# Two kinds of scan product in two PSUM banks, or one bank for one kind and two for the other

## The chip, the cores and the metric

The kernel runs on all 8 cores of one Trainium2 chip, the same program on each with other data. The metric is the device time of the slowest core in microseconds (us). Below, PE is TensorE, DVE is VectorE, ACT is ScalarE, POOL is GpSimd and SP is SyncE. PSUM, the memory that PE writes, is used here as eight banks of 2 KB for each of 128 partitions.

## The reference

A bidirectional encoder block over x of 4 x 4096 x 1024. What is computed, in short:

```
u = rms_norm(x); pool_x, pool_z, m_x, m_z = split(u @ w_in)
y_pool = (window means of pool_x, minus itself) @ pool_w * scale * silu(pool_z)
c = silu(conv5(m_x)); q, k = blockdiag(c); v = blockdiag(m_x); gates = linear(q, k, v)
h = scan forward + scan backward (chunks of 128 tokens, 4 heads of 256):
    s   = (q k^T) * decay mask          within the chunk
    out = s v + q C                     C: carried 256 x 256 matrix with its normaliser
    C   = decay * C + k^T v
y_m = (norm(h) * w + skip * c) * silu(m_z)
out = rms_norm(x + concat(y_pool, y_m) @ w_out)
```

## The kernel before

Each core takes one half of one sequence: 2048 own tokens (tiles 16 to 31 of 128 tokens) and the other 2048 (tiles 0 to 15) only for the carried state. The host flips the sequence for half of the cores. Three stages follow one another, each closed by a barrier of all engines.

Stage 1 (to about 400 us): normalise, transpose, project, and compute the pooling branch. Stage 2 (400 to 967 us): for blocks b = 0 to 7 of four tiles, `s1` projects, `s2` convolves and forms q, k, v and gates, and `fscan` runs the forward scan. Only blocks 4 to 7 (own tokens, from 676 us) form outputs of the scan. Block b's scan is interleaved piece by piece with `s1(b+2)` and `s2(b+1)`; block 7's (from 915 us) has nothing beside it. Stage 3 (from 967 us): for T from 31 down to 16, `rscan(T)` runs beside `final_a(T+1)` (normalisation, transposes into `tp`, and eight products on DVE, L876) and `final_b(T+2)` (the output projection, L888, two groups of 16 matmuls, each closed by the addition on DVE at L892, and then sum of squares on ACT, two small operations on POOL, and the scaled output on DVE, L898).

The order on each engine is that of emission; an engine waits in its own queue and all behind waits too. The class `Sched` writes waits from resources: an operation waits for the last writer of what it reads, and for the last writer and all readers of what it writes. The resource of a PSUM tile is the whole tile, whatever columns are touched. PE never waits for itself.

`scan_step` is one head of one chunk, in three pieces: (1) `ks` (k times a gate), the two matmuls A = k q^T at L633, and DVE's `st` = A times mask at L635; (2) the three matmuls B = st v + q C at L638 and L641; (3) the two matmuls `PD` = k^T v at L645, DVE's update of the state (`cstate`, L648), three small operations `dn` (L652 to L656) on a column of B, the output from B (`hf`: L753 on DVE, in block 7 L756 on ACT; `hh`: L841 on DVE in the reverse scan), and the copy `cb` of the state. Heads 0 and 1 are interleaved, then heads 2 and 3, so PE's order in a pair is A, A, B, B, PD, PD, with a piece of other work after each in the forward scan's blocks 4 to 6, and as long as it lasts in the reverse scan. "The second A" below is that of head 1 or head 3.

Banks: `tp` 1, `mm` 3 (rotated by `next_mm` over all other matmuls), `sab` 2, `PD` 2. Head h uses `sab[h % 2]`, with A in columns 0 to 127 and B in columns 128 to 384 of the same bank.

Of the kernel before, what the change touches and what calls it, by code (L numbers as in the profile page):

```python
# [18 lines left out]
FILL_EVERY = 0  # L19
# [132 lines left out]
def build_program(stop_after=None):  # L152
    nc = bass.Bass("TRN2", target_bir_lowering=False)
# [39 lines left out]
    glob = ExitStack()  # L193
# [3 lines left out]
    def sb(stack, name, shape, dt):  # L197
        uniq[0] += 1
        return Tl(stack.enter_context(nc.sbuf_tensor(f"sb{uniq[0]}_{name}", shape, dt)), name)

    def psum(name, shape, dt):
        return Tl(glob.enter_context(nc.psum_tensor(f"ps_{name}", shape, dt)), name)

    TP = [psum(f"tp{i}", [128, 8, 128], BF16) for i in range(1)]
    MM = [psum(f"mm{i}", [128, 512], F32) for i in range(3 if FILL_EVERY <= 0 else 2)]
    DUMMY = psum("dummy", [128, 512], F32) if FILL_EVERY > 0 else None
    SAB = [psum(f"sab{i}", [128, 512], F32) for i in range(2)]
    PD = [psum(f"pd{i}", [128, 512], F32) for i in range(2)]
    cnt = {"tp": 0, "mm": 0}

    def next_tp():
        cnt["tp"] += 1
        return TP[cnt["tp"] % len(TP)]

    def next_mm():
        cnt["mm"] += 1
        return MM[cnt["mm"] % len(MM)]

    fill = {"n": 0, "every": FILL_EVERY, "cnt": 0}

    def keep_warm():
        if fill["every"] <= 0 or (S.limit is not None and S.nops >= S.limit):
            return
        fill["cnt"] += 1
        if fill["cnt"] % fill["every"] == 0:
            nc.tensor.matmul(DUMMY.t[:, 0:512], lhsT=IDB.t[:, :], rhs=JUNK.t[:, 0:512], start=True, stop=True)
            fill["n"] += 1

    def ilv(*gens):
        active = [g for g in gens if g is not None]  # L230
        while active:
            for g in list(active):
# [36 lines left out]
    JUNK = sb(glob, "junk", [128, D], BF16)  # L269
# [250 lines left out]
    run(wdma_seq[0])  # L520
    run(ilv(seq(*[g for k in range(5) for g in (p0_block(k, UTD[k % 2]), wdma_seq[k] if k > 0 else None)]), fold_gen()))
    fold_tmp_res = [BDT.r, WG.r]
    fold_tmp.close()
    UTP = sb(ph, "utp", [128, 8, 512], BF16)
    for r in fold_tmp_res:
        UTP.r.readers.update(r.readers)
        if r.last_w is not None:
            UTP.r.readers[("w", r.name)] = r.last_w
    S.dma("act", UTD[1].t[:, :, 0:128], UT_s[:, :, 15 * 128:16 * 128], reads=[ut_res[3]], writes=[UTD[1].r])
    run(px_tile(UTD[1], 0, 15))  # L530
    load_ut(UTD[0], 4)
# [78 lines left out]
    def scan_step(bufs, T, d, h, QTt, q_r, KTt, k_r, ktok, vx, want_out, out_cb):  # L610
        ST, KS, DN, CST_, CB = bufs
        g0 = T * 32
        gr = gs_res[T]
        col = d * 4 + h
        a_s = GS.t[:, g0 + col:g0 + col + 1]
        a_e = GS.t[:, g0 + 8 + col:g0 + 9 + col]
        fl = GS.t[:, g0 + 16 + col:g0 + 17 + col]
        dec = GS.t[:, g0 + 24 + col:g0 + 25 + col]
        mask = LF if d == 0 else LR
        sab = SAB[h % 2]  # L620
        A = sab.t[:, 0:128]
        B = sab.t[:, 128:385]
        st, ks, dn = ST[h], KS[h], DN[h]
        cst_, cb = CST_[h], CB[h]
        if SCAN_ON_DVE[0]:
            S.op("dve", lambda e: e.tensor_scalar(out=ks.t[:], in0=ktok.t[:, h * 256:(h + 1) * 256], scalar1=a_e, scalar2=None,
                                                  op0=ALU.mult), reads=[ktok.r, gr["ae"]], writes=[ks.r])
        else:
            S.op("act", lambda e: e.activation(out=ks.t[:], in_=ktok.t[:, h * 256:(h + 1) * 256], func=AF.Copy, scale=a_e),
                 reads=[ktok.r, gr["ae"]], writes=[ks.r])  # L630
        if want_out:
            for dc in range(2):
                S.op("pe", lambda e: e.matmul(A, lhsT=KTt(dc), rhs=QTt(dc), start=(dc == 0), stop=(dc == 1)),  # L633
                     reads=[k_r, q_r], writes=[sab.r])
            S.op("dve", lambda e: e.scalar_tensor_tensor(out=st.t[:], in0=A, scalar=a_s, in1=mask, op0=ALU.mult, op1=ALU.mult),  # L635
                 reads=[sab.r, gr["as"], CST.r], writes=[st.r])
            yield
            S.op("pe", lambda e: e.matmul(B, lhsT=st.t[:], rhs=vx.t[:, h, :], start=True, stop=False),  # L638
                 reads=[st.r, vx.r], writes=[sab.r])
            for dc in range(2):  # L640
                S.op("pe", lambda e: e.matmul(B, lhsT=QTt(dc), rhs=cb.t[:, dc, :], start=False, stop=(dc == 1)),  # L641
                     reads=[q_r, cb.r], writes=[sab.r])
        yield
        for dc in range(2):
            S.op("pe", lambda e: e.matmul(PD[dc].t[:, 0:257], lhsT=ks.t[:, dc * 128:(dc + 1) * 128], rhs=vx.t[:, h, :],  # L645
                                          start=True, stop=True), reads=[ks.r, vx.r], writes=[PD[dc].r])
        for dc in range(2):
            S.op("dve", lambda e: e.scalar_tensor_tensor(out=cst_.t[:, dc, :], in0=cst_.t[:, dc, :], scalar=dec,  # L648
                                                          in1=PD[dc].t[:, 0:257], op0=ALU.mult, op1=ALU.add),
                 reads=[cst_.sub(dc), gr["dec"], PD[dc].r], writes=[cst_.sub(dc)])  # L650
        if want_out:
            S.op("dve", lambda e: e.tensor_scalar(out=dn.t[:, 0:1], in0=B[:, 256:257], scalar1=fl, scalar2=None, op0=ALU.max),  # L652
                 reads=[sab.r, gr["fl"]], writes=[dn.r])
            S.op("dve", lambda e: e.scalar_tensor_tensor(out=dn.t[:, 1:2], in0=B[:, 256:257], scalar=-1.0, in1=dn.t[:, 0:1],
                                                          op0=ALU.mult, op1=ALU.max), reads=[sab.r, dn.r], writes=[dn.r])
            S.op("dve", lambda e: e.reciprocal(out=dn.t[:, 2:3], in_=dn.t[:, 1:2]), reads=[dn.r], writes=[dn.r])  # L656
            out_cb(h, B, dn.t[:, 2:3], sab.r, dn.r)
        if SCAN_ON_DVE[0]:
# [83 lines left out]
    def fscan(b):  # L742
# [3 lines left out]
        for i in range(4):  # L746
# [267 lines left out]
```

How the kernel before makes its waits and increments, by code:

```python
    def _wait(self, e, tok, raw=False):  # L49
        kind, x, c = tok
        key = (kind, x)
        if kind == "eng" and x == e and (e == "pe" or not (self.SAME_ENGINE_SYNC or raw)):
            return
        if self.waited[e].get(key, 0) >= c:
            return
        sem = self.sem[x] if kind == "eng" else self.dma_sems[x]
        self.engs[e].wait_ge(sem, c)
        self.nwaits += 1
        self.waited[e][key] = c
# [18 lines left out]
    def op(self, e, emit, reads=(), writes=()):  # L78
        if self.limit is not None and self.nops >= self.limit:
            return None
        self._deps(e, reads, writes)
        inst = emit(self.engs[e])
        self.count[e] += 1
        self.nops += 1
        if DEBUG:
            import sys
            self.log.append((self.nops, e, sys._getframe(1).f_lineno))
        inst.then_inc(self.sem[e], 1)
        tok = ("eng", e, self.count[e])
        self._commit(tok, reads, writes)
        return tok
# [1 line left out]
    def dma(self, e, out, in_, reads=(), writes=(), **kw):  # L93
# [14 lines left out]
            self.dma_next["hw"] = (self.dma_next["hw"] + 1) % (len(self.dma_sems) - self.n_sw)  # L108
        if self.dma_cnt[k] > 0:
            self._wait(e, ("dma", k, 16 * self.dma_cnt[k]))
        inst = self.engs[e].dma_start(out=out, in_=in_, **kw)
        self.dma_cnt[k] += 1
        inst.then_inc(self.dma_sems[k], 16)
        tok = ("dma", k, 16 * self.dma_cnt[k])
        self._commit(tok, reads, writes)
```

## Time and profile before

| | us |
|---|---|
| median of 3 runs (1362.62 to 1367.9) | 1362.96 |
| the profiled execution, whole | 1361.85 |
| its span, slowest core (0) | 1360.4 |
| spans of the cores | 1330.7 to 1360.4 |
| PE busy (share of the span) | 915.1 (67%) |
| DVE busy | 615.8 (45%) |
| ACT busy | 496.5 (36%) |
| POOL busy | 110.4 (8%) |

The chain that ended last is PE for 50% of the span, DVE 15%, DMA 12%, waits that no record explains 9%, ACT 8%. A row of the timeline has the start, the duration, the engine with its line and operation, what it writes and reads, and, where the engine sat idle before it, how long and whose end released it. "x2" means that two such operations stand in one row. Matmuls overlap: two of 128 columns in one row of 0.27 or 0.37 us are issued 0.13 or 0.21 us before what follows.

### The profile page before, as it was taken

The page shows a single profiled execution, that of the slowest core. Times are in us where ns is not written, and L with a number is a line of the kernel's source. Part 1 is how long each engine was busy: PE and PEld are TensorE (multiplying, and loading weights), DVE is VectorE, ACT ScalarE, POOL GpSimd, SP SyncE. Part 2 cuts the span into 40 slices and gives each one's busy share as a digit, 9 for nine tenths or more (in the row PEclk, how much of TensorE's full clock was granted, in tenths as well). Part 3 has the DMA queues.
Part 4 walks back from the last instruction along what each step waited for, and adds up shares of the span by engine and source line. Part 5 has one row for each costly group of instructions (what it writes and reads, how often), then busy time and mean ns, then how long its engine had stood idle before and what let it go on. Part 6 is the DMA issues. An engine that isn't in the chain of part 4 may idle for free.

```text
span 1360.4 us, 20234 instructions; the slowest of 8 cores (1330.7 to 1360.4 us)
## 1 busy us (share of the span) xinstructions
PE 915.1 (67%) x5496; PEld 495.7 (36%) x5496; DVE 615.8 (45%) x1891; ACT 496.5 (36%) x976; POOL 110.4 (8%) x202
## 2 busy tenths in 40 slices
PE   3212498999939889878787767655136675767665
PEld 3210144455534544544545344432013232323232
DVE  1331115244140154554445456565146667667664
ACT  2331032333313553454655273614122333333331
POOL 1221000000010000000000000000102212121121
PEclk9999698999979788788697786755557878878788
DMA  9899605331241101101515041411598575756521
GB/s 214 227 225 214 129 17 158 99 93 58 55 122 39 32 1 32 32 1 32 169 48 172 16 148 70 163 55 41 119 207 211 150 182 137 185 130 173 145 73 47
DMA packets 183213, 150.39 MB, mean 111 GB/s; under 512 B 104512, under 2 KB 159040, under 8 KB 182848
## 3 DMA queue, kind: packets, MB, share of 16 engines
q1 hardware_dynamic: 156240, 103.72, 26.9%
q0 software_dynamic: 8736, 15.76, 7.5%
q10 hardware_dynamic: 18128, 29.63, 7.3%
q8 instruction: 48, 0.79, 0.2%
q14 instruction: 61, 0.50, 0.2%
HBM read 110.32 MB, written 54.53 MB: 121 GB/s over the span
## 4 chain that ended last, share of the span: by engine, by line
PE 50%; DVE 15%; DMA 12%; issue 9%; ACT 8%; SPq 2%; POOL 2%; DVEq 1%; ACTq 0%; POOLq 0%
PE ps_mm L370 17%; PE ps_mm L888 8%; DVE sb_cstate L648 5%; DMA sb_xt<-xl 4%; PE ps_mm L687 4%; PE ps_mm L407 3%; DMA sb_ut<-UT_s 3%; DMA UT_s<-sb_ut 3%; PE ps_pd L645 2%; SPq L111 2%; PE ps_sab L641 2%; PE ps_sab L633 2%; PE ps_mm L726 1%; PE ps_sab L638 1%; DVE sb_ypt L447 1%
## 5 line engine op out<-in xcount | busy, mean ns | idle before, releaser
L648 DVE SCALAR_TENSOR_TENSOR sb_cstate<-sb_cstate,sb_gs,ps_pd 128x257 f32<-128x257 f32 x384 | 167.3, 477 | 159.3 <-PE ps_pd L645 159.2
L645 PE MATMUL ps_pd<-sb_vx,sb_ks 128*128 128x257 bf16 x384 | 102.5, 322 | 87.9 <-DVE sb_cstate L648 83.1
L370 PE MATMUL ps_mm<-sb_ut,sb_w_mx 128*128 128x512 bf16 x512 | 130.9, 413 | 13.7 <-DMA sb_ut<-UT_s 13.7
L370 PE MATMUL ps_mm<-sb_ut,sb_w_rest 128*128 128x512 bf16 x512 | 113.4, 379 | 0.0
L407 PE MATMUL ps_mm<-sb_w_rest,sb_ut 128*128 128x512 bf16 x272 | 68.6, 404 | 50.1 <-DMA sb_ut<-UT_s 38.5
L888 PE MATMUL ps_mm<-sb_w_out,sb_yp 128*128 128x512 bf16 x256 | 94.7, 512 | 2.3 <-POOL sb_ym L878 2.3
L645 PEld LDWEIGHTS ps_pd<-sb_vx,sb_ks 128*128 128x128 bf16 x384 | 40.0, 108 | 147.0 <-issue 131.7
L661 ACT ACTIVATE sb_cb<-sb_cstate 128x514 bf16<-128x514 f32 x80 | 50.4, 630 | 110.0 <-PE ps_pd L645 48.7
L410 DVE CAST sb_px<-ps_mm 128x512 bf16<-128x512 f32 x34 | 23.4, 689 | 143.0 <-PE ps_tp L355 85.0
L687 PE MATMUL ps_mm<-sb_mxt,sb_cd 128*128 128x512 bf16 x320 | 78.1, 383 | 9.7 <-POOL sb_mxt L675 9.0
L671 ACT ACTIVATE sb_mxt<-ps_mm 128x512 bf16<-128x512 f32 x64 | 38.2, 597 | 121.5 <-PE ps_mm L370 81.5
L370 PEld LDWEIGHTS ps_mm<-sb_ut,sb_w_mx 128*128 128x128 bf16 x512 | 53.6, 106 | 76.0 <-issue 29.9
L888 PE MATMUL ps_mm<-sb_w_out,sb_ym 128*128 128x512 bf16 x256 | 73.7, 420 | 0.0
L447 DVE SCALAR_TENSOR_TENSOR sb_ypt<-ps_mm,sb_vec,sb_spz 128x128 bf16<-128x128 f32 x128 | 44.8, 350 | 55.4 <-PE ps_mm L441 43.4
L370 PEld LDWEIGHTS ps_mm<-sb_ut,sb_w_rest 128*128 128x128 bf16 x512 | 49.2, 98 | 56.6
L355 PE MATMUL ps_tp<-sb_idb,sb_xn 128*128 128x128 bf16 x256 | 28.2, 278 | 61.2 <-DVE sb_xn L340 53.6
L340 DVE SCALAR_TENSOR_TENSOR sb_xn<-sb_xt,sb_ssr,sb_bc 128x1024 bf16<-128x1024 f32 x32 | 40.9, 1279 | 51.4 <-POOL sb_ssr L327 37.4
L323 ACT ACTIVATE sb_junk<-sb_xt 128x1024 bf16<-128x1024 f32 x32 | 33.7, 1054 | 81.1 <-DMA sb_xt<-xl 81.1
L866 ACT ACTIVATE sb_hn<-sb_hh,sb_rs 128x256 bf16<-128x256 f32 x64 | 34.6, 588 | 72.9 <-DVE sb_rs L862 72.9
L638 PE MATMUL ps_sab<-sb_vx,sb_st 128*128 128x257 bf16 x128 | 43.2, 337 | 26.3 <-DVE sb_st L635 13.3
L633 PE MATMUL ps_sab<-sb_qtb,sb_ktb 128*128 128x128 bf16 x128 | 21.4, 263 | 57.5 <-DVE sb_hf L753 43.2
L635 DVE SCALAR_TENSOR_TENSOR sb_st<-ps_sab,sb_gs,sb_cst 128x128 bf16<-128x128 f32 x128 | 43.2, 345 | 32.4 <-PE ps_sab L633 30.8
(116 smaller groups left out, 1549.6 us busy)
## 6 DMA issues: line engine op xcount, KB each, us to landing
sb_xt<-xl ACTq DMA_DIRECT2D x32, 512.0 KB, 9.1
sb_ut<-UT_s ACTq DMA_DIRECT2D x12, 1024.0 KB, 7.6
HF_s<-sb_hf SPq DMA_DIRECT2D x16, 512.0 KB, 2.7
sb_hf<-HF_s SPq DMA_DIRECT2D x16, 512.0 KB, 6.9
sb_xt<-xl SPq DMA_DIRECT2D x16, 512.0 KB, 5.2
out<-sb_outt SPq DMA_DIRECT2D x16, 512.0 KB, 3.3
sb_w_rest<-w_in POOLq DMA_DIRECT2D x3, 2048.0 KB, 32.1
UT_s<-sb_ut SPq DMA_DIRECT2D x5, 1024.0 KB, 10.1
```

Source lines behind the costliest of these rows:

```text
L340: S.op("dve", lambda e: e.scalar_tensor_tensor(out=xn.t[:], in0=xt.t[:], scalar=SSR.t[:, c + 2:c + 3], in1=G_IN, op0=ALU.mult, op1=ALU.mul ...
L370: S.op("pe", lambda e: e.matmul(ps.t[:, 0:ntok], lhsT=W.t[:, kc, wcol0 + cc * 128: wcol0 + (cc + 1) * 128], rhs=UT.t[:, kc, 0:ntok], start ...
L407: S.op("pe", lambda e: e.matmul(ps.t[:, 0:512], lhsT=UTb.t[:, kc, i * 128:(i + 1) * 128], rhs=WR.t[:, kc, cg * 512:(cg + 1) * 512], start= ...
L447: S.op("dve", lambda e: e.scalar_tensor_tensor(out=ypt.t[:, oc, :], in0=ps.t[:, c4 * 128:(c4 + 1) * 128], scalar=PSCALE(oc), in1=spz.t[:, ...
L633: S.op("pe", lambda e: e.matmul(A, lhsT=KTt(dc), rhs=QTt(dc), start=(dc == 0), stop=(dc == 1)), reads=[k_r, q_r], writes=[sab.r])
L635: S.op("dve", lambda e: e.scalar_tensor_tensor(out=st.t[:], in0=A, scalar=a_s, in1=mask, op0=ALU.mult, op1=ALU.mult), reads=[sab.r, gr["as ...
L638: S.op("pe", lambda e: e.matmul(B, lhsT=st.t[:], rhs=vx.t[:, h, :], start=True, stop=False), reads=[st.r, vx.r], writes=[sab.r])
L645: S.op("pe", lambda e: e.matmul(PD[dc].t[:, 0:257], lhsT=ks.t[:, dc * 128:(dc + 1) * 128], rhs=vx.t[:, h, :], start=True, stop=True), read ...
L648: S.op("dve", lambda e: e.scalar_tensor_tensor(out=cst_.t[:, dc, :], in0=cst_.t[:, dc, :], scalar=dec, in1=PD[dc].t[:, 0:257], op0=ALU.mul ...
L661: S.op("act", lambda e: e.activation(out=cb.t[:, :, :], in_=cst_.t[:, :, :], func=AF.Copy), reads=cst_.all(), writes=[cb.r])
L687: S.op("pe", lambda e: e.matmul(ps.t[:, 0:512], lhsT=CD.t[:, cc * 5 + j, :], rhs=mx.t[:, cc, j:j + 512], start=(j == 0), stop=(j == 4)), r ...
L888: S.op("pe", lambda e: e.matmul(ps.t[:, 0:512], lhsT=lhs, rhs=WO.t[:, k, half * 512:(half + 1) * 512], start=(k == 0), stop=(k == 15)), re ...
```

## The change

Three things are changed. First, PSUM tiles are allocated anew at the start of each stage: stage 1 has `tp` 1 and `mm` 3 and no scan tiles, stage 2 `mm` 3, `SA` 1, `SB` 2, `PD` 2 and no `tp`, stage 3 `tp` 1, `mm` 2, `SA` 1, `SB` 2, `PD` 2. Second, A of every head is written to the one bank `SA[0]`. Third, B of head h is written to `SB[h % 2]`. A switched-off filler matmul (`FILL_EVERY` is 0) is replaced by `pass`. No instruction that computes is added or removed.

```diff
-    TP = [psum(f"tp{i}", [128, 8, 128], BF16) for i in range(1)]
-    MM = [psum(f"mm{i}", [128, 512], F32) for i in range(3 if FILL_EVERY <= 0 else 2)]
-    SAB = [psum(f"sab{i}", [128, 512], F32) for i in range(2)]
-    PD = [psum(f"pd{i}", [128, 512], F32) for i in range(2)]
+    def set_psum(tp, mm, scan):
+        if pstate["stack"] is not None:
+            pstate["stack"].close()
+        st = pstate["stack"] = ExitStack()
...
+        TP[:] = [psum(f"tp{i}", [128, 8, 128], BF16) for i in range(tp)]
+        MM[:] = [psum(f"mm{i}", [128, 512], F32) for i in range(mm)]
+        SA[:] = [psum("sa", [128, 512], F32)] if scan else []
+        SB[:] = [psum(f"sb{i}", [128, 512], F32) for i in range(2)] if scan else []
+        PD[:] = [psum(f"pd{i}", [128, 512], F32) for i in range(2)] if scan else []
+
+    set_psum(tp=1, mm=3, scan=False)
...
     ph = ExitStack()
+    set_psum(tp=0, mm=3, scan=True)
...
-        sab = SAB[h % 2]
-        A = sab.t[:, 0:128]
-        B = sab.t[:, 128:385]
+        abank, bbank = SA[0], SB[h % 2]
+        A = abank.t[:, 0:128]
+        B = bbank.t[:, 0:257]
...
-                     reads=[k_r, q_r], writes=[sab.r])
+                     reads=[k_r, q_r], writes=[abank.r])
...
-                 reads=[sab.r, gr["as"], CST.r], writes=[st.r])
+                 reads=[abank.r, gr["as"], CST.r], writes=[st.r])
             yield
...
-                 reads=[st.r, vx.r], writes=[sab.r])
+                 reads=[st.r, vx.r], writes=[bbank.r])
...
-                     reads=[q_r, cb.r], writes=[sab.r])
+                     reads=[q_r, cb.r], writes=[bbank.r])
...
-                 reads=[sab.r, gr["fl"]], writes=[dn.r])
+                 reads=[bbank.r, gr["fl"]], writes=[dn.r])
...
-            out_cb(h, B, dn.t[:, 2:3], sab.r, dn.r)
+            out_cb(h, B, dn.t[:, 2:3], bbank.r, dn.r)
...
     ph = ExitStack()
+    set_psum(tp=1, mm=2, scan=True)
```

## Rows read from the trace of the kernel before

**Rows 1.** Busy us by stage: PE, PEld, DVE, ACT, POOL; PEclk, DMA share, GB/s
```profile
915.00:967.00 52.00, 26.29 (x110) 11.33 (x110) 26.37 (x97) 21.45 (x46) 0.00 (x0) 0.50 0.13 51
...
1111.00:1332.00 221.00, 147.56 (x690) 66.65 (x690) 150.98 (x492) 74.68 (x142) 41.36 (x50) 0.81 0.55 145
```

**Rows 2.** Waits of PE, 676 to 963 us: us in total, times, longest
```profile
PE ps_sab L633 <- DVE sb_hf L753: 43.2, 32, 3.1
PE ps_sab L633 <- ACT sb_hf L756: 12.9, 13, 1.2
```

**Rows 3.** Waits of PE, 1003 to 1332 us
```profile
PE ps_sab L633 <- DVE sb_hh L841: 13.9, 16, 1.0
```

**Rows 4.** Timeline, forward, 861 us: start, us, engine, line, operation, [idle before <- releaser]
```profile
861.10 0.48 DVE L753 TENSOR_SCALAR sb_hf<-ps_sab,sb_dn 128x256 f32<-128x256 f32 x1
...
861.73 0.27 PE L633 MATMUL ps_sab<-sb_qtb,sb_ktb 128*128 128x128 bf16 x2 [1.50 <-DVE sb_hf L753]
...
862.03 0.34 DVE L635 SCALAR_TENSOR_TENSOR sb_st<-ps_sab,sb_gs,sb_cst 128x128 bf16<-128x128 f32 x1
...
862.52 0.38 PE L638 MATMUL ps_sab<-sb_vx,sb_st 128*128 128x257 bf16 x1
```

**Rows 5.** Timeline, forward scan beside the large projection, 690 us
```profile
690.25 0.34 DVE L635 SCALAR_TENSOR_TENSOR sb_st<-ps_sab,sb_gs,sb_cst 128x128 bf16<-128x128 f32 x1
...
690.65 0.27 PE L633 MATMUL ps_sab<-sb_qtb,sb_ktb 128*128 128x128 bf16 x2
```

**Rows 6.** Timeline, ends of a forward block, 892 and 901 us
```profile
891.86 0.37 PE L633 MATMUL ps_sab<-sb_qtb,sb_ktb 128*128 128x128 bf16 x2 [1.54 <-DVE sb_hf L753]
...
892.94 0.34 DVE L635 SCALAR_TENSOR_TENSOR sb_st<-ps_sab,sb_gs,sb_cst 128x128 bf16<-128x128 f32 x1
...
901.23 0.38 PE L638 MATMUL ps_sab<-sb_vx,sb_st 128*128 128x257 bf16 x1 [0.42 <-DVE sb_st L635]
...
901.83 0.42 PE L638 MATMUL ps_sab<-sb_vx,sb_st 128*128 128x257 bf16 x1
```

**Rows 7.** Timeline, last forward block, scan alone, 932 us
```profile
932.10 0.35 DVE L635 SCALAR_TENSOR_TENSOR sb_st<-ps_sab,sb_gs,sb_cst 128x128 bf16<-128x128 f32 x1
932.26 0.47 ACT L756 ACTIVATE sb_hf<-ps_sab,sb_dn 128x256 f32<-128x256 f32 x1 [0.49 <-DVE sb_dn L656]
...
932.88 0.37 PE L633 MATMUL ps_sab<-sb_qtb,sb_ktb 128*128 128x128 bf16 x2 [1.12 <-ACT sb_hf L756]
```

**Rows 8.** Timeline, reverse scan, second pair of a tile, 1060 us
```profile
1060.98 0.28 PE L633 MATMUL ps_sab<-sb_qt,sb_ktt 128*128 128x128 bf16 x2
...
1062.41 0.60 DVE L635 SCALAR_TENSOR_TENSOR sb_st<-ps_sab,sb_gs,sb_cst 128x128 bf16<-128x128 f32 x2
...
1062.93 0.68 DVE L892 TENSOR_TENSOR sb_oo<-ps_mm,sb_xt 128x512 f32<-128x512 f32 x1
...
1065.25 0.19 POOL L293 TENSOR_SCALAR sb_ss<-sb_ss 128x1 f32<-128x1 f32 x1
```

**Rows 9.** Timeline, reverse scan, second pair, the other pattern, 1104 us
```profile
1104.25 0.42 PE L633 MATMUL ps_sab<-sb_qt,sb_ktt 128*128 128x128 bf16 x2
...
1104.66 0.60 DVE L635 SCALAR_TENSOR_TENSOR sb_st<-ps_sab,sb_gs,sb_cst 128x128 bf16<-128x128 f32 x2
...
1105.80 0.69 DVE L892 TENSOR_TENSOR sb_oo<-ps_mm,sb_xt 128x512 f32<-128x512 f32 x1 [0.54 <-PE ps_sab L638]
```

**Rows 10.** Timeline, reverse scan, first pair of a tile, 1090 us
```profile
1090.73 0.37 PE L633 MATMUL ps_sab<-sb_qt,sb_ktt 128*128 128x128 bf16 x2 [0.88 <-DVE sb_hh L841]
...
1092.53 0.34 DVE L635 SCALAR_TENSOR_TENSOR sb_st<-ps_sab,sb_gs,sb_cst 128x128 bf16<-128x128 f32 x1
...
1092.76 0.37 PE L633 MATMUL ps_sab<-sb_qt,sb_ktt 128*128 128x128 bf16 x2
```

**Rows 11.** Timeline, four matmuls of the output projection at either clock
```profile
1092.93 1.87 PE L888 MATMUL ps_mm<-sb_w_out,sb_yp 128*128 128x512 bf16 x4
...
1094.97 1.02 PE L888 MATMUL ps_mm<-sb_w_out,sb_ym 128*128 128x512 bf16 x4
```

More of the change, by code:

```diff
@@ L199, in sb, with psum @@
         return Tl(stack.enter_context(nc.sbuf_tensor(f"sb{uniq[0]}_{name}", shape, dt)), name)
-    def psum(name, shape, dt):
-        return Tl(glob.enter_context(nc.psum_tensor(f"ps_{name}", shape, dt)), name)
-    TP = [psum(f"tp{i}", [128, 8, 128], BF16) for i in range(1)]
-    MM = [psum(f"mm{i}", [128, 512], F32) for i in range(3 if FILL_EVERY <= 0 else 2)]
-    DUMMY = psum("dummy", [128, 512], F32) if FILL_EVERY > 0 else None
-    SAB = [psum(f"sab{i}", [128, 512], F32) for i in range(2)]
-    PD = [psum(f"pd{i}", [128, 512], F32) for i in range(2)]
+    pstate = {"stack": None, "n": 0}
+    TP, MM, SA, SB, PD = [], [], [], [], []
+    def set_psum(tp, mm, scan):
+        if pstate["stack"] is not None:
+            pstate["stack"].close()
+        st = pstate["stack"] = ExitStack()
+        def psum(name, shape, dt):
+            pstate["n"] += 1
+            return Tl(st.enter_context(nc.psum_tensor(f"ps{pstate['n']}_{name}", shape, dt)), name)
+        TP[:] = [psum(f"tp{i}", [128, 8, 128], BF16) for i in range(tp)]
[4 more added lines that the diff above has]
+    set_psum(tp=1, mm=3, scan=False)
     cnt = {"tp": 0, "mm": 0}
@@ L225, in keep_warm @@
         if fill["cnt"] % fill["every"] == 0:
-            nc.tensor.matmul(DUMMY.t[:, 0:512], lhsT=IDB.t[:, :], rhs=JUNK.t[:, 0:512], start=True, stop=True)
+            pass
             fill["n"] += 1
@@ L652, in scan_step @@
             S.op("dve", lambda e: e.tensor_scalar(out=dn.t[:, 0:1], in0=B[:, 256:257], scalar1=fl, scalar2=None, op0=ALU.max),
-                 reads=[sab.r, gr["fl"]], writes=[dn.r])
+                 reads=[bbank.r, gr["fl"]], writes=[dn.r])
             S.op("dve", lambda e: e.scalar_tensor_tensor(out=dn.t[:, 1:2], in0=B[:, 256:257], scalar=-1.0, in1=dn.t[:, 0:1],
-                                                          op0=ALU.mult, op1=ALU.max), reads=[sab.r, dn.r], writes=[dn.r])
+                                                          op0=ALU.mult, op1=ALU.max), reads=[bbank.r, dn.r], writes=[dn.r])
             S.op("dve", lambda e: e.reciprocal(out=dn.t[:, 2:3], in_=dn.t[:, 1:2]), reads=[dn.r], writes=[dn.r])
-            out_cb(h, B, dn.t[:, 2:3], sab.r, dn.r)
+            out_cb(h, B, dn.t[:, 2:3], bbank.r, dn.r)
         if SCAN_ON_DVE[0]:
```

## The prediction

> **What bounds the kernel now.** I read three views, in this order. The busy times by stage come first, because the change touches only the stages in which scan outputs are formed. In block 7's scan, PE and DVE are each busy for half of the 52 us and PE's granted clock is 0.50, so PE runs at 1.2 GHz throughout; in the reverse scan no engine is busy over 70% and the clock is 0.81, a mix of both levels [rows 1]. Neither stretch is bound by one engine. They are bound by a chain that goes back and forth between PE and DVE, and a change of who waits for whom is felt. The waits of PE come second. In the forward scan PE sat for 43.2 us before A until DVE had formed the output of an earlier head, and for 12.9 us until ACT had (block 7) [rows 2]; in the reverse scan for 13.9 us [rows 3]. These (70 us) are the waits that the change removes, since A no longer shares a bank with B. The timeline comes third, at the second A of a pair and at what follows it, because the change adds a wait there.
>
> **What is removed.** A of head h waited until B of head h-2 had been read (L753, L756 or L841). It now need not. What stood behind A on PE (a piece of the other work) is released with the first A of a pair.
>
> **What is added.** All four heads write A to one bank. So the second A waits until `st` (L635) of the head before has read the first A. Behind it on PE stand a piece of the other work, B, B and PD, and so everybody that waits for them. The old wait at the same place was for the output of an earlier head. On DVE that output comes just before `st`. So where DVE forms the outputs, the new wait always ends later than the old one; where ACT does, it can end earlier. The price of a pair is (end of `st`) + 0.14 us - (old start of the second A), and the 0.14 us is the step from DVE to PE in the rows: `st` ends at 862.37 and B starts at 862.52 [rows 4].
>
> **Forward scan, blocks 4 to 6 (24 pairs).** I went through the second A of each pair.
> - In the typical pair, it started at 861.73, right after `hf`. DVE had still to do `cb`, `ks` and `st`, which ended at 862.37. New start 862.51, price 0.78 us [rows 4]. PE then ran without a gap to PD, by the chain of waits, so the 0.78 us reaches the state update. There are 11 such pairs: 11 x 0.78 = 8.6 us.
> - Beside the large projection PE is late itself: `st` ended at 690.59 and A started at 690.65. Price 0.08 us, two pairs [rows 5], 0.2 us.
> - Where the gate operations stand before `st`, A started at 891.86 and `st` ended at 893.28: price 1.56 us [rows 6]. One pair so; two of the same form in blocks 4 and 5 I take at 1.0. Together 3.6 us; half of it may be hidden, as the gate operations follow the delayed matmuls only in part, so 2.8.
> - At the end of a block PE has no other work, and the chain went `st`, B, B. B now has A before it, and the second `st` comes later: A 0.37, step 0.11, `st` 0.34, step 0.14, together 0.97 us from the first `st` to the second B where the rows have 0.60 (901.23 to 901.83) [rows 6]. Price 0.37 us, four pairs, 1.5 us.
> - The remaining four pairs stand where ACT's convolution work or PE itself is the bound, `st` having ended long before, or three evacuations standing in ACT's queue. Price 0, the cover being that queue; without it 0.78 each.
>
> Sum 13.1 us. I take 12, as some of ACT's queue covers more than those four; bounds 8 and 18.
>
> **Block 7 (8 pairs).** Here ACT forms the output. The second A started at 932.88 after ACT's `hf` (ended 932.73), while `st` had ended at 932.45 [rows 7]. It can start at 932.59: 0.29 us earlier, and the chain runs from it to the second `st` and B. Seven pairs: -2.0 us. The first pair still follows a DVE output.
>
> **Reverse scan, second pair of a tile.** This is the largest term. DVE has eight products of `final_a` (L876) queued before `st`. In nine tiles the second A started at 1060.98 while the first `st` ended only at 1062.75 [rows 8]. So A moves to 1062.89. Behind it stand four matmuls of the output projection, the last of the group, then the addition L892, which had started at 1062.93. Four such matmuls take 1.02 us at the full clock and 1.87 at half [rows 11]. New start of L892: 1062.89 + 0.13 (A) + 1.02 = 1064.04, which is 1.1 us later, and 2.0 at half clock. From L892 the chain runs over ACT, POOL (ss at 1065.25 [rows 8]) and the scaled output to the state update of head 2, which is queued behind it on DVE; about 0.1 us of slack lies there. In five tiles the clock was already at half: A started at 1104.25, `st` ended at 1105.00, L892 at 1105.80 [rows 9]. New: A 1105.14, L892 at 1105.14 + 0.13 + 1.02 = 1106.3 (+0.5), or + 0.21 + 1.87 = 1107.2 (+1.4). Mean over the 14 tiles (the first two have no full projection beside them): (9 x 1.2 + 5 x 0.9) / 14 = 1.1 us.
>
> **Reverse scan, first pair.** The first A started at 1090.73 after `hh`; it comes up to 1 us earlier, with its piece of projection, but then PE stops at the second A, which started at 1092.76 and now waits for `st` (ended 1092.87), so 1093.01: +0.25 [rows 10]. In four tiles DVE and not PE is late at the next addition, which takes 0.1 of it back on the mean: +0.15. To this comes the clock: four matmuls went from 1.87 to 1.02 us [rows 11] when PE had been busy since 1090.73 without a gap; now a gap of over 1 us lies in that stretch. If the rise comes two pieces later, that is 2 x 0.85 = 1.7 us, with the scan's own matmuls 2.1; if it comes at the same time, 0. I take 0.3, nearer to 0, because the same matmuls are done and only 0.25 us later.
>
> Sum for the reverse scan: 14 x (1.1 + 0.15 + 0.3) = 22 us; bounds 14 x 0.65 = 9 and 14 x 3.5 = 49.
>
> **The rest.** `mm` goes from 3 to 2 in the reverse scan, where only `final_b` uses it, two groups a tile. A group starts four pieces after the evacuation of the one before last, so price 0; if that cover went, it would be one L892, 0.69 us a tile [rows 8]. The third stage's `tp` and all of stage 1 keep their banks; price 0.
>
> Total: 1361.85 + 12 - 2 + 22 = 1393.9 us for an execution like the profiled one; the median before is 1.1 above it, so 1395.
>
> **The skill against this.** Rows 8 show PE writing one head's A 1.4 us before DVE reads the other head's, in different banks. The Trainium skill (PSUM — Partial Sum Buffer, section on bank collisions) says that two engines must be kept apart by bank and quadrant, not by address: other columns of the one bank would not save the new wait. The Trainium skill (Perfetto Trace Analysis, Matmuls) has independent matmul groups rotate through different banks so that evacuation overlaps; by this the shared A bank costs, and with the row above the trace agrees.
>
> **Rivals.**
> - The clock amplifies it. The idle stretches before the second A keep PE at half clock for the pieces after it in most tiles: second pair 1.8, first pair 0.15 + 1.7, so 14 x 3.6 = 51 us, with 14 from the forward scan and block 7 together, near their upper bound: 1428. For it: five tiles of 14 already fall to half clock after short gaps [rows 9]. Against: PE's total work is the same. Chance 0.17.
> - Most is absorbed. Gate and ACT work hide half of the forward term, and the reverse scan's additions were due late on DVE anyway, so that only 0.5 us a tile is left: 6 - 2 + 7 = 11, so 1374. Against: L892 cannot start before its matmuls, and these stand behind A. Chance 0.15.
> - It doesn't do anything that counts: one wait is exchanged for another of the same length, as in rows 5. 1363 to 1369. Chance 0.06.
> - Faster. If at the second A `st` has already ended when the old wait ends, as in block 7 [rows 7], each of the 64 pairs gives 0.29 us: 1363 - 18.6 = 1344. It decides from the point where DVE has at most 0.1 us of work between the output and `st`. For it: 70 us of removed waits [rows 2, 3]. Against: `cb`, `ks` or the eight products stand there in all rows but those. The Trainium skill (Perfetto Trace Analysis, Matmul Optimizations) asks for all 8 banks to be in use. Stage 2 comes to use eight where it used seven, and by that rule this side would hold. Chance 0.04.
>
> **How the numbers follow.** The forecast has 0.58 and spans 1380 to 1415. The range of 8 in 10 leaves out the faster case, the lowest edge of the unchanged one and the upper end of the clock case: 1370 to 1425. A measurement of this kernel can tell about 0.5% (7 us) from no change. Slower by more than that: 0.58 + 0.17 + 0.15 = 0.90, of which I give 0.02 to the same side for the low edge: 0.88. Same 0.08, faster 0.04.
>
> **What would show it.** In the profile of the changed kernel the wait of PE before A for `hf` and `hh` is gone, and a wait for `st` (L635) is in its place, longer in total in the reverse scan. The second A there starts 0.14 us after `st`, and L892 over 1 us after it. A tile of the reverse scan takes 1 to 2 us more. Block 7's pairs take 0.29 us less than now. Up to 676 us nothing moves. The prediction is wrong if L892 keeps its distance from L876, or if the waits for `st` are short.

## The result, and the profile after

The changed kernel takes 1414.9 us in the median against 1364.2 for the kernel before. The ratio is 1.035, with a 95% interval of 1.031 to 1.038: about 47 us slower. Some executions on this chip take some per cent longer whatever the kernel; ratios and intervals compare the others, and e2 below, of whose four executions three were slow, was timed again as e11. Slower was right; the forecast of 1395 was 20 us under it, and the change itself costs 47 us where I had 32. The page of the changed kernel: the span, the busy times (us, share, count), and the chain by engine.

```profile
span 1409.1 us, 20110 instructions; the slowest of 8 cores (1393.2 to 1409.1 us)
...
PE 925.2 (66%) x5496; PEld 500.7 (36%) x5496; DVE 619.5 (44%) x1891; ACT 497.3 (35%) x976; POOL 110.3 (8%) x202
...
PE 48%; DVE 16%; DMA 12%; issue 10%; ACT 7%; POOL 3%; SPq 2%; DVEq 1%; ACTq 0%; POOLq 0%
```

49 us of span were added. The same work is done, and DVE, ACT and POOL are busy for the same time within 4 us; PE is busy for 10 us more (925.2 for 915.1), because more of its matmuls ran at half clock. The rest was lost in waiting. By stage (columns as in [rows 1]), first the kernel before on core 0, then the changed one on core 7. The first stretch goes from the first A of block 4 to ACT's first output of block 7; it is called "blocks 4 to 6" below, though it also holds block 7's first pair. The second goes from there to the last second A and is called "block 7". The third is 13 tiles of the reverse scan.

```profile
676.20:919.30 243.10, 174.37 (x1103) 101.54 (x1103) 132.06 (x491) 111.31 (x232) 0.91 (x5) 0.74 0.28 97
919.30:957.10 37.80, 20.40 (x87) 8.77 (x87) 20.86 (x77) 18.26 (x40) 0.00 (x0) 0.50 0.11 43
1044.60:1326.50 281.90, 187.14 (x884) 84.93 (x884) 192.31 (x625) 95.45 (x182) 53.76 (x65) 0.82 0.57 148
```

```profile
680.70:938.20 257.50, 174.17 (x1105) 104.21 (x1105) 133.44 (x491) 111.74 (x231) 0.91 (x5) 0.73 0.26 91
938.20:974.80 36.60, 19.33 (x85) 8.93 (x86) 20.88 (x77) 18.07 (x40) 0.00 (x0) 0.50 0.11 44
1064.00:1375.00 311.00, 194.56 (x884) 87.13 (x884) 194.17 (x625) 95.45 (x182) 53.76 (x65) 0.79 0.51 134
```

Blocks 4 to 6 went from 243.1 to 257.5 us (+14.4), block 7 from 37.8 to 36.6 (-1.2), the 13 tiles from 281.9 to 311.0 (+29.1, which is 2.24 each). The start of the reverse scan adds 2 us, and the remaining 4.5 us of difference between the two spans arose before the first A of block 4, on two different cores. PE's granted clock in the reverse tiles fell from 0.82 to 0.79.

The waits of PE in the changed kernel (us in total, times, longest), forward scan and then the 13 tiles:

```profile
PE ps_sa L645 <- DVE sb_st L647: 55.8, 23, 5.0
PE ps_sa L645 <- DVE sb_zg L590: 18.7, 6, 3.6
```

```profile
PE ps_sa L645 <- DVE sb_st L647: 39.1, 26, 2.1
```

The waits before A for `hf` and `hh` [rows 2, 3] are gone. The new ones are for `st`. Those that the profile puts down to `zg`, a gate operation on DVE, are waits for `st` as well, as the rows at such a place show:

```profile
738.12 0.34 DVE L647 SCALAR_TENSOR_TENSOR sb_st<-ps_sa,sb_gs,sb_cst 128x128 bf16<-128x128 f32 x1
738.39 0.16 DVE L590 TENSOR_TENSOR sb_zg<-ps_mm,sb_bc 128x16 f32<-128x16 f32 x1
...
738.62 0.37 PE L645 MATMUL ps_sa<-sb_qtb,sb_ktb 128*128 128x128 bf16 x2 [2.63 <-DVE sb_zg L590]
```

`zg` stands behind `st` on DVE and is only the operation that ended last before A. In all 25 pairs of the first stretch the second A starts 0.14 or 0.15 us after the end of `st`.

The second pair of a tile, changed kernel, core 7 (start, duration, operation, idle time before), which answers to [rows 8]:

```profile
1128.34 1.03 PE L901 MATMUL ps_mm<-sb_w_out,sb_ym 128*128 128x512 bf16 x4
...
1128.92 2.15 DVE L889 SCALAR_TENSOR_TENSOR sb_t<-ps_tp,sb_vec,sb_sc 128x128 f32<-128x128 bf16 x8
1130.99 0.34 DVE L647 SCALAR_TENSOR_TENSOR sb_st<-ps_sa,sb_gs,sb_cst 128x128 bf16<-128x128 f32 x1
...
1131.48 0.27 PE L645 MATMUL ps_sa<-sb_qt,sb_ktt 128*128 128x128 bf16 x2 [2.11 <-DVE sb_st L647]
...
1131.59 1.02 PE L901 MATMUL ps_mm<-sb_w_out,sb_ym 128*128 128x512 bf16 x4
...
1132.72 0.69 DVE L905 TENSOR_TENSOR sb_oo<-ps_mm,sb_xt 128x512 f32<-128x512 f32 x1 [0.51 <-PE ps_sb L650]
```

`st` of head 2 ends at 1131.33 behind the eight products (L889), A of head 3 starts 0.15 us later after 2.11 us of idle PE, and the addition L905 starts 1.24 us after A. The first pair of the next tile, which answers to [rows 10]:

```profile
1138.43 0.37 PE L645 MATMUL ps_sa<-sb_qt,sb_ktt 128*128 128x128 bf16 x2
...
1138.66 1.86 PE L901 MATMUL ps_mm<-sb_w_out,sb_yp 128*128 128x512 bf16 x4
...
1140.86 0.48 DVE L854 SCALAR_TENSOR_TENSOR sb_hh<-ps_sb,sb_dn,sb_hf 128x256 f32<-128x256 f32 x1
...
1141.26 0.34 DVE L647 SCALAR_TENSOR_TENSOR sb_st<-ps_sa,sb_gs,sb_cst 128x128 bf16<-128x128 f32 x1
...
1141.74 0.37 PE L645 MATMUL ps_sa<-sb_qt,sb_ktt 128*128 128x128 bf16 x2 [1.22 <-DVE sb_st L647]
...
1141.91 1.91 PE L901 MATMUL ps_mm<-sb_w_out,sb_yp 128*128 128x512 bf16 x4
...
1144.26 1.91 PE L901 MATMUL ps_mm<-sb_w_out,sb_ym 128*128 128x512 bf16 x4
...
1146.61 1.04 PE L901 MATMUL ps_mm<-sb_w_out,sb_ym 128*128 128x512 bf16 x4
...
1147.90 0.69 DVE L905 TENSOR_TENSOR sb_oo<-ps_mm,sb_xt 128x512 f32<-128x512 f32 x1 [1.75 <-PE ps_pd L657]
```

A of head 0 comes early, right behind PD, and its four matmuls end at 1140.5. Then PE is idle for 1.22 us. The next two pieces run at half clock as well (1.91 us for four matmuls), and only the fourth, at 1146.61, takes 1.04 us, where in [rows 11] of the kernel before the third took 1.02. Over the 13 tiles the third piece took between 1.02 and 1.81 us before, and 1.91 us in every tile now. I had named such a late rise as possible and given it only 0.3 us.

To compare tiles, I took from the timeline of the slowest core the mean over the same 13 tiles (from one scaled output, L898 or its counterpart, to the next) of these times in us after the tile's start. "Close 1" and "close 2" are the starts of the two additions that close the groups of the projection.

| kernel | A head 0 | A head 1 | close 1 | A head 3 | close 2 | tile |
|---|---|---|---|---|---|---|
| before | 3.47 | 5.54 | 10.70 | 16.50 | 18.33 | 21.68 |
| changed | 2.47 | 5.80 | 12.00 | 19.33 | 20.57 | 23.92 |
| e3 | 2.48 | 5.80 | 11.96 | 19.29 | 20.53 | 23.88 |
| e4 | 2.46 | 4.38 | 10.31 | 17.13 | 18.74 | 22.09 |
| e5 | 3.47 | 5.80 | 10.95 | 18.28 | 19.57 | 22.92 |
| e6 | 2.46 | 5.54 | 11.91 | 19.24 | 20.48 | 23.83 |
| e7 | 2.48 | 5.80 | 11.60 | 17.01 | 19.02 | 22.45 |
| e9 | 3.48 | 5.80 | 10.89 | 16.99 | 18.80 | 22.17 |
| e12 | 2.47 | 5.54 | 11.47 | 16.86 | 18.83 | 22.18 |

The difference does not hang on the core: over the eight cores the mean tile took 21.67 to 21.80 us before and 23.86 to 23.97 us in the changed kernel.

### The profile page after: what moved, and what is told of

Same layout as the page of the kernel before. It is cut to its first block, busy times and chain, and to the rows that moved or that the text cites. A ratio compares the mean times of both kernels' runs of the same rounds, so it can differ in the third digit from the quotient of the medians.

```text
span 1409.1 us, 20110 instructions; the slowest of 8 cores (1393.2 to 1409.1 us)
## 1 busy us (share of the span) xinstructions
PE 925.2 (66%) x5496; PEld 500.7 (36%) x5496; DVE 619.5 (44%) x1891; ACT 497.3 (35%) x976; POOL 110.3 (8%) x202
## 4 chain that ended last, share of the span: by engine, by line
PE 48%; DVE 16%; DMA 12%; issue 10%; ACT 7%; POOL 3%; SPq 2%; DVEq 1%; ACTq 0%; POOLq 0%
PE ps_mm L381 17%; PE ps_mm L901 6%; DVE sb_cstate L660 5%; DMA sb_xt<-xl 4%; PE ps_mm L699 4%; PE ps_mm L418 3%; PE ps_pd L657 3%; DMA UT_s<-sb_ut 3%; DMA sb_ut<-UT_s 3%; SPq L111 2%; PE ps_sb L653 2%; DVE sb_t L889 2%; POOL sb_ym L891 2%; PE ps_mm L738 2%; DVE sb_ypt L458 1%
## 5 line engine op out<-in xcount | busy, mean ns | idle before, releaser
L418 PE MATMUL ps_mm<-sb_w_rest,sb_ut 128*128 128x512 bf16 x272 | 72.1, 419 | 49.8 <-DMA sb_ut<-UT_s 36.8
L901 PE MATMUL ps_mm<-sb_w_out,sb_ym 128*128 128x512 bf16 x256 | 79.3, 442 | 0.0
L645 PE MATMUL ps_sa<-sb_qtb,sb_ktb 128*128 128x128 bf16 x128 | 22.6, 273 | 77.6 <-DVE sb_st L647 55.8
L645 PE MATMUL ps_sa<-sb_qt,sb_ktt 128*128 128x128 bf16 x128 | 21.1, 258 | 75.3 <-DVE sb_st L647 49.5
L647 DVE SCALAR_TENSOR_TENSOR sb_st<-ps_sa,sb_gs,sb_cst 128x128 bf16<-128x128 f32 x128 | 44.4, 347 | 43.8 <-PE ps_sa L645 41.8
```

Of the source, the lines that this page charges most:

```text
L418: S.op("pe", lambda e: e.matmul(ps.t[:, 0:512], lhsT=UTb.t[:, kc, i * 128:(i + 1) * 128], rhs=WR.t[:, kc, cg * 512:(cg + 1) * 512], start= ...
L901: S.op("pe", lambda e: e.matmul(ps.t[:, 0:512], lhsT=lhs, rhs=WO.t[:, k, half * 512:(half + 1) * 512], start=(k == 0), stop=(k == 15)), re ...
```

## The experiments

The theory: the loss is the new wait of the second A for `st`, and in the reverse scan a later rise of PE's clock. The first rival: it is the allocation. The parts come first.

**e1, allocation alone.** A and B share a bank again, in the new allocation by stage.

```diff
-        abank, bbank = SA[0], SB[h % 2]
-        B = bbank.t[:, 0:257]
+        abank = bbank = SB[h % 2]
+        B = bbank.t[:, 128:385]
```

> Only the allocation by stage is done: two mm banks instead of three in the reverse scan, tp freed in the forward scan; A and B of a head stay in one of two banks as before. Theory (the new wait of the second A for st is the whole loss, two mm banks are enough): same as before, 1360 to 1368 us, ratio 1.000 +- 0.003. Rival (the third mm bank was needed in the reverse scan): slower by 5 to 20 us of the 50, and PE waits before L901's first matmul for the addition on DVE.

Measured: ratio 1.001 (0.999 to 1.004), tile 21.68 us. The third `mm` bank was of no use in the reverse scan, and the freed bank alone is none in the forward scan.

**e2 and e11, the split in the forward scan alone.** The same kernel twice; only e11's numbers are used.

```diff
+        if d == 1:
+            abank = bbank = SB[h % 2]
...
+        else:
+            abank, bbank = SA[0], SB[h % 2]
...
```

> The split in one A bank and two B banks is made in the forward scan alone; the reverse scan keeps A and B of a head in one bank. Theory: blocks 4 to 6 take 14.5 us more, as in the changed kernel, block 7 1.3 us less, the reverse scan 21.7 us per tile as before; in all +13 us, 1377 us, ratio 1.010. Rival (the forward loss is caused or changed by something else, such as addresses in PSUM): anything outside 1370 to 1383.

> The split in the forward scan alone, timed again. Theory: blocks 4 to 6 take 257.5 us instead of 243.1, block 7 36.6 instead of 37.9, a tile of the reverse scan 21.7 us; ratio 1.008 to 1.012, which with the reverse scan's 1.024 gives the whole change's 1.035. Rival: the parts do not add up.

Measured (e11): ratio 1.010 (1.008 to 1.013); blocks 4 to 6 took 256.9 us, block 7 36.6, a tile 21.72.

**e3, the split in the reverse scan alone.** The condition of e2 with `d == 0`.

> The split is made in the reverse scan alone. Theory: a tile of the reverse scan takes 23.9 us instead of 21.7, +29 us over 13 tiles and about 2 in the first tiles, so 1395 us, ratio 1.023; with the forward split's 13 us the two parts add up to the whole. Rival (the stages interact over the barrier, over transfers or the clock): the two parts do not add up to 47 us.

Measured: ratio 1.024 (1.020 to 1.028), tile 23.88. With e11 the parts give 3.4%, the whole 3.5%: they add up.

**e4, three joint banks in rotation.** The same scan banks as in the change, used otherwise: each holds A and B of one head.

```diff
-        abank, bbank = SA[0], SB[h % 2]
+        abank = bbank = (SA + SB)[ROTN[0] % 3]
+        ROTN[0] += 1
...
-        B = bbank.t[:, 0:257]
+        B = bbank.t[:, 128:385]
```

> The same three banks (SA, SB, SB) hold A and B of a head together and are taken in rotation, head after head, so that the second A waits for the output of three heads earlier instead of one or two. Theory (what counts is how far back the reader is that A waits for): faster than before, block 7 by 0.3 us or more a pair, and the reverse scan by 0.4 to 1 us per tile, since the second A no longer waits for the output just before st: 1345 to 1358 us. Rival (the second A's wait was no part of the chain in the kernel before, as B waits for st anyway): 1360 to 1368, no change.

Measured: 1359.0 us in its fastest run, beside 1359.9 for the fastest run of the kernel before; without an interval, so the total is open and the stretches are read. The 1345 to 1358 us that I expected were missed, and so was the gain in the reverse scan. Blocks 4 to 6 took 237.6 us (243.1 before), block 7 32.4 (37.8), but the tiles 22.09 each (21.68). In block 7 of this kernel, core 3:

```profile
923.75 0.37 PE L647 MATMUL ps_sa<-sb_qtb,sb_ktb 128*128 128x128 bf16 x2 [0.64 <-ACT sb_hf L770]
...
924.61 0.47 ACT L770 ACTIVATE sb_hf<-ps_sb,sb_dn 128x256 f32<-128x256 f32 x1 [0.48 <-DVE sb_dn L670]
924.72 0.34 DVE L649 SCALAR_TENSOR_TENSOR sb_st<-ps_sa,sb_gs,sb_cst 128x128 bf16<-128x128 f32 x1
...
924.95 0.37 PE L652 MATMUL ps_sb<-sb_vx,sb_st 128*128 128x257 bf16 x1 [0.83 <-DVE sb_st L649]
924.95 0.32 PEld L655 LDWEIGHTS ps_sb<-sb_cb,sb_qtb 128*128 128x128 bf16 x2
```

The second A (923.75) is done well before `hf` of the previous head 1 or 3 starts (924.61), where in the kernel before it stood behind that `hf` [rows 7]. The second `st` follows the first at once and waits for nothing. In the reverse scan the second A came 1.2 us earlier too, and close 1 by 0.4; yet A of head 3 came 0.6 us later than before. Freed waits did not end the tile sooner. The trace shows what delayed A of head 3. PE in one tile, core 3:

```profile
1085.73 1.87 PE L903 MATMUL ps_mm<-sb_w_out,sb_yp 128*128 128x512 bf16 x4
1087.39 0.42 PE L647 MATMUL ps_sb<-sb_qt,sb_ktt 128*128 128x128 bf16 x2
1087.60 1.45 PE L903 MATMUL ps_mm<-sb_w_out,sb_yp 128*128 128x512 bf16 x4
...
1089.24 1.02 PE L903 MATMUL ps_mm<-sb_w_out,sb_ym 128*128 128x512 bf16 x4
...
1096.89 1.91 PE L903 MATMUL ps_mm<-sb_w_out,sb_yp 128*128 128x512 bf16 x4
...
```

In the second pair the piece at 1096.89, ahead of A of head 3, runs at half clock. It does so throughout in 11 of the 13 tiles and for part of it in one more; in the kernel before it took 1.03 us in 9 of 13. In the first pair both A come early (2.46 and 4.38 us into the tile) with no gap between them, and there the clock rises earlier, on the mean, than in any other kernel of the table (close 1 at 10.31): the third piece took 1.03 us in 12 of 13 tiles. So an early first A alone does not put off the rise. Why the clock has fallen by the second pair was not tried.

**e5, a wait added to the changed kernel.** In the reverse scan A of head 0 is held back as it used to be.

```diff
-                     reads=[k_r, q_r], writes=[abank.r])
+                     reads=[k_r, q_r], writes=[abank.r, bbank.r] if d == 1 and h == 0 else [abank.r])
```

> The changed kernel with one wait added: in the reverse scan A of head 0 waits again for the output of head 2 of the tile before (as in the kernel before). The second A still waits for st. Theory (PE's early piece of work followed by a gap of 1.2 us before the second A puts off the rise of the clock, and that costs 1.1 us per tile): the added wait makes the kernel faster, the addition on DVE that closes the first group of a tile starts near 10.9 us after the tile's start instead of 12.0, the tile takes 22.6 to 23.3 us instead of 23.9, and the total is 8 to 15 us under the changed kernel's: 1399 to 1407. Rival (the second A's lateness of 0.26 us itself is what delays the rise): 1412 to 1417, no change.

Measured: ratio 1.020 (1.016 to 1.023), against 1.035 for the changed kernel: some 20 us faster with one wait more (14 to 28 us with both intervals taken together); the 13 tiles of the traces account for 13 us of it. By the ratio the total is 1391, below the 1399 to 1407 expected; close 1 (10.95) and the tile (22.92) came as expected. PE in the first pair, core 5:

```profile
1115.87 0.37 PE L645 MATMUL ps_sa<-sb_qt,sb_ktt 128*128 128x128 bf16 x2 [0.88 <-DVE sb_hh L854]
1116.10 1.86 PE L901 MATMUL ps_mm<-sb_w_out,sb_yp 128*128 128x512 bf16 x4
1118.16 0.37 PE L645 MATMUL ps_sa<-sb_qt,sb_ktt 128*128 128x128 bf16 x2 [0.20 <-DVE sb_st L647]
1118.32 1.91 PE L901 MATMUL ps_mm<-sb_w_out,sb_yp 128*128 128x512 bf16 x4
...
1120.68 1.25 PE L901 MATMUL ps_mm<-sb_w_out,sb_ym 128*128 128x512 bf16 x4
...
```

PE now has 0.20 us of idle time before the second A instead of 1.22, and the clock rises within the piece at 1120.68, in the third piece of the tile and not after it.

**e6, A of head 1 freed from `st`.** It goes into columns 257 to 384 of `SB[1]`, beside its own B, in the reverse scan.

```diff
...
+        abank = bbank if d == 1 and h == 1 else SA[0]
+        A = abank.t[:, 257:385] if d == 1 and h == 1 else abank.t[:, 0:128]
```

> The changed kernel, but in the reverse scan A of head 1 stands in the bank of its own B, so that the second A of the first pair waits for the output of head 3 (as before) and not for st; A of head 3 still waits for st, A of head 0 still waits for nothing. Theory (the gap counts, not the 0.26 us): the second A starts at 5.54 instead of 5.80 us, but the gap before it is still 0.9 us, so the tile takes 23.4 to 23.9 us and the total is 1407 to 1415. Rival (the wait for st in the first pair causes the late clock): the first group closes near 10.7 us, the tile takes 22.6 us, total 1398.

Measured: ratio 1.035 (1.031 to 1.039), tile 23.83, close 1 at 11.91: no gain. The wait for `st` in the first pair is not what delays the clock; with e5 and e4 (second A early as well) this leaves the gap between the early first A and the second.

**e7, `st` ahead of the products.** In `final_a` of the changed kernel:

```diff
                  reads=[HN.sub(cc // 2), IDB.r], writes=[tp.r])
+        yield
         for cc in range(8):
```

> The changed kernel with one edit of order: a pause between the transposes and the eight products on DVE, so that st of head 2 is queued on DVE ahead of the eight products instead of behind them. Theory (A of head 3 is late because st stands behind 2.15 us of products): A of head 3 comes 1.5 us or more earlier, L892's counterpart 0.7 to 1.2 us earlier, the tile takes 22.7 to 23.3 us, total 1399 to 1407. Rival (the products themselves, or the path over ACT and POOL, set the end of the tile): 1412 to 1417.

Measured: ratio 1.018 (1.015 to 1.021), tile 22.45. Both are better than expected. Second pair, core 4:

```profile
1125.72 0.34 DVE L647 SCALAR_TENSOR_TENSOR sb_st<-ps_sa,sb_gs,sb_cst 128x128 bf16<-128x128 f32 x1
...
1125.98 2.15 DVE L890 SCALAR_TENSOR_TENSOR sb_t<-ps_tp,sb_vec,sb_sc 128x128 f32<-128x128 bf16 x8
...
1126.21 0.27 PE L645 MATMUL ps_sa<-sb_qt,sb_ktt 128*128 128x128 bf16 x2
...
1128.05 0.34 DVE L647 SCALAR_TENSOR_TENSOR sb_st<-ps_sa,sb_gs,sb_cst 128x128 bf16<-128x128 f32 x1
1128.31 0.68 DVE L906 TENSOR_TENSOR sb_oo<-ps_mm,sb_xt 128x512 f32<-128x512 f32 x1
```

`st` of head 2 goes first, A of head 3 starts 0.15 us after it (17.01 us into the tile and not 19.3), and the addition again stands behind the products and the second `st` on DVE. Of the 1.47 us per tile, 0.4 came by close 1 (11.60), which lies before the edit's place: the third piece now ran at half clock throughout (1.91 us) in 7 of 13 tiles and not in all. That the other length of the tile does this is my reading; no run tries it alone.

**e9, e5 and e7 together.**

> The changed kernel with both edits of the reverse scan: A of head 0 held back until the output of head 2 is formed, and st of head 2 queued ahead of the eight products. Theory (the reverse scan's loss is the gap ahead of the second A, which puts off the clock's rise, plus st behind the products): both gains add up, the tile takes 21.6 to 22.2 us as in the kernel before, and only the forward scan's 13 us are left: 1376 to 1386. Rival (the two edits gain the same time twice, by the clock): no better than the better of the two, 1390 to 1397.

Measured: ratio 1.014 (1.010 to 1.017), some 1383 us by the ratio, tile 22.17, both as expected. The forward split alone is 1.010. So the two edits take back 1.75 us of the 2.24 per tile; 0.49 are left. Of these 0.19 stand at close 1 (10.89).

**e12, a wait taken away from the kernel before.** Joint banks, but A of head 0 has its own in the reverse scan.

```diff
+        bbank = SB[h % 2]
+        abank = SA[0] if d == 1 and h == 0 else bbank
...
-        B = bbank.t[:, 0:257]
+        B = bbank.t[:, 128:385]
```

> The two joint banks of the kernel before, with one wait taken away and none added: in the reverse scan A of head 0 has a bank of its own and no longer waits for the output of head 2. Theory (an early piece of PE work followed by a gap puts off the clock's rise): slower than before although a wait is gone; the first A starts at 2.5 us after the tile's start instead of 3.5, the second at 5.54 as before, the first group closes at 11.3 to 12.0 instead of 10.6, the tile takes 22.3 to 22.8 us instead of 21.7, total 1370 to 1378. Rival (waits removed can only help or do nothing): 1355 to 1366, tile 21.7 us or less.

Measured: ratio 1.005 (1.002 to 1.008), tile 22.18, close 1 at 11.47. Slower, as the theory has it, but less than expected (the tile is under the 22.3 to 22.8 us): tiles with close 1 near 11.0 and near 12.0 alternate. A tile of the later kind, PE's pieces of projection on core 0:

```profile
1119.20 1.86 PE L902 MATMUL ps_mm<-sb_w_out,sb_yp 128*128 128x512 bf16 x4
...
1122.19 1.91 PE L902 MATMUL ps_mm<-sb_w_out,sb_yp 128*128 128x512 bf16 x4
...
1124.54 1.91 PE L902 MATMUL ps_mm<-sb_w_out,sb_ym 128*128 128x512 bf16 x4
...
1126.89 1.37 PE L902 MATMUL ps_mm<-sb_w_out,sb_ym 128*128 128x512 bf16 x4
```

PE is at half clock through three pieces and part of the fourth (1.37), with the second A where it was in the kernel before. The early piece (1119.20) is the only thing that moved. In the changed kernel and in e6 all 13 tiles have three pieces at half clock throughout, in e12 6 of 13, every other one. In the kernel before none has.

**e8 and e10, towards a faster version.** e8 rotates three joint banks in the forward scan and keeps two in the reverse scan; e10 adds the edit of e7 to that.

```diff
+        abank = bbank = (SA + SB)[ROTN[0] % 3] if d == 0 else SB[h % 2]
+        ROTN[0] += 1
...
-        B = bbank.t[:, 0:257]
+        B = bbank.t[:, 128:385]
```

> Three banks in rotation for A and B together in the forward scan only; in the reverse scan two banks as in the kernel before. Theory (the forward gain of three banks, 5.7 us in blocks 4 to 6 and 5.5 in block 7, does not depend on the reverse scan): 1352 us, ratio 0.992. Rival (the gain is lost at the barrier or in the transfers behind it, where the chain is DMA): 1360 to 1366.

> Three banks in rotation in the forward scan, two in the reverse scan, and st of head 2 queued ahead of the eight products. Theory (in the kernel before no matmul waits for st before the second A, and the addition on DVE stands behind products and st in either order): no gain from the order where A does not wait for st, 1356 to 1363, as without it. Rival (st ahead of the products starts B of head 2 earlier and takes the tile under 21.7 us): 1340 to 1352.

Measured: e8 ratio 0.994 (0.991 to 0.996), e10 0.994 (0.991 to 0.996). Both beat both kernels, by 0.6% against the one before: blocks 4 to 6 take 238.6 us and block 7 32.4 in either, 10 us less in all (9 if one measures to block 7's last output, since the last second A itself now stands earlier in its pair), and a tile 21.8 us, no more than 0.15 from the kernel before. Without the wait for `st`, the order on DVE is worth nothing. In the kernel before, the forward scan's chain went through the second A's wait for the output of two heads earlier; a third bank removes that. The Trainium skill (Perfetto Trace Analysis, section Matmul Optimizations) asks for all 8 banks to be in use. The runs agree in part: eight banks gained 0.6% where the reader that A waits for was moved further back, gained nothing where the added bank stood free (e1), and the change used eight too and lost 3.5%.

## Why the prediction was right, and where its size was off

**The new wait.** Right in place and in its step. A starts 0.14 or 0.15 us after `st` in the rows of the changed kernel above; the waits for `hf` and `hh` are gone; e1 and e6 exclude allocation and the first pair's wait as causes, and e7 shows that the place of `st` on DVE counts.

**Forward scan, blocks 4 to 6.** Forecast +12 (bounds 8 and 18), measured +14.4 in the changed kernel and +13.8 in e11. It is inside the bounds, a little over the sum. From the first output of one block to that of the next the kernels differ by 5.3, 6.1 and 2.4 us, and by 0.7 us before block 4's first output. I had priced four pairs at nothing because ACT's queue or PE would cover them. The changed kernel shows no pair that is covered so: in all 25 the second A starts 0.14 or 0.15 us behind `st` and not later. How the excess splits by pair was not tried by itself.

**Block 7.** Forecast -2.0, measured -1.2. Second A and `st` in the changed kernel:

```profile
950.72 0.35 DVE L647 SCALAR_TENSOR_TENSOR sb_st<-ps_sa,sb_gs,sb_cst 128x128 bf16<-128x128 f32 x1
...
951.22 0.37 PE L645 MATMUL ps_sa<-sb_qtb,sb_ktb 128*128 128x128 bf16 x2 [1.91 <-DVE sb_st L647]
...
951.70 0.35 DVE L647 SCALAR_TENSOR_TENSOR sb_st<-ps_sa,sb_gs,sb_cst 128x128 bf16<-128x128 f32 x1 [0.63 <-PE ps_sa L645]
...
952.30 0.37 PE L650 MATMUL ps_sb<-sb_vx,sb_st 128*128 128x257 bf16 x1
```

A follows `st` as forecast, and the second `st` starts 0.48 us after A as before. But the second B starts 1.08 us after its A. In the pair of [rows 7], whose A started at 932.88, it was 0.98:

```profile
933.86 0.37 PE L638 MATMUL ps_sab<-sb_vx,sb_st 128*128 128x257 bf16 x1
```

A now starts 0.15 us behind `st` where it started 0.43 us behind it, so the gain of 0.28 us per pair is there (forecast 0.29); less the 0.1 us it is some 0.17, and 1.2 us in seven pairs. B has a wait of its own for `hf` now, but that `hf` ends 0.95 us before B starts, so B does not stand waiting for it; where the 0.1 us comes from stays open.

**Reverse scan, second pair.** Forecast +1.1 us from the closing addition on. From close 1 to close 2 the tile went from 7.63 to 8.57 us: +0.94. The mean is right, its parts are not. In the nine tiles of the kind of [rows 8] the stretch was 7.33 us, so +1.24, where I had 1.2. In the four others it was 8.31 us, since PE ran part of it at half clock, so only +0.26, where I had 0.9: in the changed kernel all 13 tiles run this stretch at full clock (1.03 us for four matmuls), and that gave back most of the price. I had not seen this; that the mean still fits is in part luck.

**Reverse scan, first pair.** This is the mis-sized term of the sum. The second A came at +0.26 (forecast +0.25), but close 1 at +1.30, where I had 0.15 + 0.3. The 1.04 us between are the clock. I had priced this at 0 to 2.1 us and took 0.3, because the same matmuls are done and only 0.25 us later. e4, e5, e6 and e12 show why that was wrong: what counts is not how late the second A is, nor that the first is early, but that the early first A leaves a gap behind it and tears the stretch of PE work apart. I had seen the gap and counted the early start as free.

**The sum.** With 1.04 instead of 0.3 for the clock the reverse scan gives 14 x (0.94 + 0.26 + 1.04) = 31 us; with 14.4 and -1.2 that is 45, beside the measured 47. A tile takes 2.24 us more, outside the 1 to 2 us that I named as a sign. The amplified case (1428) was the right mechanism in the first pair, not in the second. The rivals "absorbed", "unchanged" and "faster" are excluded by the ratio. "Faster" had a true core: A's old wait was on the forward chain, and e8 gets 9 to 10 us out of it, but by keeping the readers of a bank further back and not by splitting A from B.

## What to carry to other kernels

When a tile is split so that two uses no longer share a bank, list for each new bank who used it last, and where that reader stands in its engine's queue. One bank for a short-lived product serialises its producers with the reader, and everything queued on the reader's engine ahead of it is paid for; rotating whole joint tiles over the same number of banks moves the wait further back instead (worth 0.6% here in the forward scan, and nothing in the reverse scan). A wait that disappears is not free of cost either: if it only lets one piece of work run early and leaves a gap behind it, PE may stay at half clock for the long stretch that follows.

## What the runs showed of the hardware that I had not expected

In the reverse scan, the third piece of four 128x512 matmuls took 1.91 us when a gap of 1.22 us stood between the first and the second, and 1.25 us with a gap of 0.20 us at the same place (e5). Adding a wait (e5) made the kernel 1.5% faster; taking one away (e12) made the other 0.5% slower. With both A early and no gap between them (e4) the third piece took 1.03 us in 12 of 13 tiles. The same first two pieces do not always have the same effect: e12 and e6 start them at the same places in the tile (2.68 and 5.67 us), yet the third piece ran at half clock throughout in 6 of 13 tiles of e12 (22.2 us each) and in all 13 of e6 (23.8 us each). Whether the length of the tile decides this was not tried by itself.
